# The taps of four convolution tiles, worked during the attention, moved from VectorE to GpSimd in a hybrid decoder layer

## Chip, cores and metric

The program runs on the 8 NeuronCores of one Trainium2 chip, the same program on every core with other data. The metric is the device time of the slowest core in microseconds (us), taken as the median of several executions.

## What is computed

One decoder layer with two parallel mixers that share one input projection. The part that matters here is the second mixer, a gated causal convolution of width 3 over the sequence, next to the attention with its three branches:

```python
def short_conv(u, c_b, c_c, conv_w, conv_b):
    v = c_c * u
    y = lax.conv_general_dilated(v, conv_w[:, None, :], window_strides=(1,), padding=[(CONV_K - 1, 0)], ...)
    return c_b * (y + conv_b)

    proj = rmsnorm(x, norm_g) @ w_in + b_in
    (q, kc, vc, ks, vs, kw, vw, g_nsa, z_attn, u, c_c, c_b, z_conv, g_merge) = jnp.split(proj, cuts, axis=-1)
    o_attn = gb[:, :, 0] * o_cmp + gb[:, :, 1] * o_sel + gb[:, :, 2] * o_win     # compressed, selected, window
    y_attn = (o_attn * jax.nn.silu(z_attn)) @ p_attn
    y_conv = (short_conv(u, c_b, c_c, conv_w, conv_b) * jax.nn.silu(z_conv)) @ p_conv
    y = gm[:, :, 0] * y_attn + gm[:, :, 1] * y_conv
    return x + y @ w_o                                                           # then a final rmsnorm
```

Batch 4, sequence 2048, width 2048, 16 heads of 128 in 4 groups. A core holds half of the tokens of one batch element (1024 tokens) and all 2048 channels of the convolution.

## The kernel before, in words

**Stages.** The input is normalised and transposed (to about 110 us), the keys and values of the compressed branch are made, then comes the attention of the 4 head groups (about 340 to 863 us), and after it the gates, the other convolution tiles, the two output projections and the last one (to 1901 us). TensorE is busy almost throughout, since the projections that are still due are cut into pieces and put between the attention's matmuls.

**Units and items.** The attention runs over 32 units: unit `u` is head group `u // 8` and query tile `u % 8` (128 queries, 4 heads). A unit has between 4 and 21 items, one for each 128 keys of the window branch and of the selected branch (`unit_items`, window items first). There are 432 items, numbered through; units 24 to 31, the last group, are items 324 to 431. For item `it` TensorE makes the scores of item `it + 2`, then a piece of a projection (`fill`), then the product of the probabilities of item `it` with the values (`values`). ScalarE takes the exponential of each score tile into one of three tiles `pT`. Then one of three things releases `values(it)`: an edge item, where causality or the window cuts through the tile, is cut by GpSimd (`cut`, an affine select over 128x512, semaphore `s_cut`); an item of the selected branch is masked by VectorE (`mask`, a TENSOR_TENSOR with `keep`, semaphore `s_msk`); any other needs the exponential alone. Edge items are numbers 0, 2 and 5 of a unit in the large units. GpSimd also cuts the compressed scores of the next unit (`cmp_cut`), for which `cmp_values` on TensorE waits.

**Convolution tiles.** The convolution has 16 tiles of 128 channels. Tiles 0 to 3 (`CONV_EARLY = 2` pairs) are made during the attention's last group: their projections `u`, `cc` and `cb` are the fill of that group, in chunks of 16 matmuls into the two banks 2 and 7. ScalarE writes `u` into `ub`, VectorE multiplies by `cc` as it evicts it (`conv`, line 998), and when the third `cc` chunk of a tile is there, `conv_step(tile, k)` works the taps, in six steps: k = 0 scales the 2 halo columns (line 1022), k = 1 makes tap 0 with the bias over all 1024 columns into `yb` (line 1029), k = 2 to 5 add tap 1 and tap 2, each in two halves of 512 columns, by one SCALAR_TENSOR_TENSOR (line 1034). Each step counts `s_cv` up by one. `conv` of a `cb` chunk (line 1004) waits for the last step and evicts `cb` times the sum. The planner puts the third `cc` chunk of tiles 0 to 3 at items 339, 346, 396 and 406 (`conv_from`); one step is issued per item from there.

**Queues.** Every engine runs its instructions in the order in which its program issues them. GpSimd's program, per item: the cut of item `it + 2` if it is an edge item, `cmp_cut` of the next unit where due, then the loads of weight panels whose slot has come free (`load`, two DMA issues of 256 KB to 512 KB each, which wait for `s_mm`). VectorE's program, per item: the convolution step of that item, the chain of the next unit's selection (`chain_step`, which ends in the transposed choice that SyncE sends out and back into `keep`), the results of the unit (`finish_step`), the mask of item `it + 2`, the evictions.

## Time and profile before

| | us |
|---|---|
| median of 3 executions, slowest core | 1904.88 |
| lowest and highest of the 3 | 1903.05, 2128.15 |
| the profiled execution, its time | 1902.97 |
| the profiled execution, span of the slowest core (core 0) | 1901.2 |
| spans of the 8 cores in it | 1897.0 to 1901.2 |

The span runs from the first to the last instruction that the profiler recorded on a core; 1.8 us of the profiled execution lie around it. All times below are microseconds from the span's start on core 0. The granted clock of TensorE is 0.995 or 0.996 on all cores, so they can be compared. The profile's page gives each engine's busy time as a share of the span and in 40 slices of 47.5 us; the attention's last group lies in slices 16 to 19.

### The profile page before, as it was taken

Reading aid. Unit: us, or ns where it says so; the run is one execution under the profiler, and the core shown is the slowest. Engines: PE = TensorE matmul, PEld = TensorE weight load, DVE = VectorE, ACT = ScalarE, POOL = GpSimd, SP = SyncE. Lnnn points to the kernel's source line nnn. Section 1 sums busy time; section 2 is a strip of 40 time slices with the busy share of each in tenths; the row PEclk is TensorE's granted clock in tenths of the full one; section 3 lists DMA queues with packets and bytes.
Section 4 is the critical chain, followed back from the end, with each engine's and each line's share of the span. In section 5 each row is a group of like instructions: output and inputs, shape, how many; then the busy total and the mean of one; then the engine's idle time right before and its main releaser. Section 6 shows DMA issues by size and latency. Waiting matters only on the chain.

```text
span 1901.2 us, 32433 instructions; the slowest of 8 cores (1897.0 to 1901.2 us)
## 1 busy us (share of the span) xinstructions
PE 1840.9 (97%) x11756; PEld 1049.0 (55%) x11802; DVE 625.3 (33%) x1624; ACT 562.8 (30%) x945; POOL 279.7 (15%) x356
## 2 busy tenths in 40 slices
PE   4999999999999999999999999999999999999998
PEld 3444475575585586554445555555444444444687
DVE  5330014554555556662113322333011111111235
ACT  4321215656656655652120111000111000111013
POOL 0101103113113112121111111111111111111200
PEclk9999999999999999999999999999999999999999
DMA  9927735325225324467576665766667576666973
GB/s 223 224 40 75 73 36 57 43 38 54 40 40 55 37 43 50 65 87 89 67 85 71 75 81 68 84 70 74 82 71 84 67 83 72 78 78 95 240 109 155
DMA packets 250697, 155.00 MB, mean 82 GB/s; under 512 B 44848, under 2 KB 242992, under 8 KB 247344
## 3 DMA queue, kind: packets, MB, share of 16 engines
q0 software_dynamic: 235616, 109.55, 52.0%
q1 hardware_dynamic: 14928, 43.38, 7.5%
q8 instruction: 99, 1.62, 0.3%
q14 instruction: 54, 0.44, 0.1%
HBM read 253.85 MB, written 8.59 MB: 138 GB/s over the span
## 4 chain that ended last, share of the span: by engine, by line
PE 91%; DMA 3%; DVE 2%; issue 2%; ACT 1%; POOL 1%; SPq 0%; DVEq 0%; ACTq 0%; POOLq 0%
PE psum L396 90%; DMA sb_KV<-w_o 2%; PE psum L407 1%; DMA sb_R<-xctx 1%; DVE sb_hT L834 1%; DMA sb_keep<-sel 0%; POOL sb_pan L1158 0%; ACT sb_pT L732 0%; DVE sb_KV L1034 0%; DVE sb_R L825 0%; ACT sb_oc L711 0%; DVE sb_pT L988 0%; DVE sb_hT L1097 0%; DVE sb_KV L998 0%; ACT sb_ex L718 0%
## 5 line engine op out<-in xcount | busy, mean ns | idle before, releaser
L396 PE MATMUL psum<-sb_hT,sb_pan 128*128 128x512 bf16 (+2 forms) x4062 | 872.4, 364 | 11.3 <-DVE sb_hT L834 8.0
L396 PEld LDWEIGHTS psum<-sb_hT,sb_pan 128*128 128x128 bf16 x4096 | 398.9, 98 | 397.7 <-issue 15.3
L396 PE MATMUL psum<-sb_hT,sb_KV 128*128 128x512 bf16 (+2 forms) x2044 | 407.1, 359 | 0.2
L396 PE MATMUL psum<-sb_R,sb_KV 128*128 128x512 bf16 (+1 forms) x1320 | 318.3, 348 | 2.9 <-ACT sb_pT L732 1.2
L396 PEld LDWEIGHTS psum<-sb_hT,sb_KV 128*128 128x128 bf16 x2048 | 199.8, 98 | 200.9
L653 ACT ACTIVATE sb_KV<-psum,sb_cA 128x512 f32<-128x512 f32 (+2 forms) x144 | 92.4, 642 | 689.7 <-PE psum L396 689.7
L732 ACT ACTIVATE sb_pT<-psum 128x512 bf16<-128x512 f32 x392 | 233.4, 597 | 205.3 <-PE psum L396 203.7
L1158 POOL DMA_DIRECT2D sb_pan<-w_in x116 | 102.2, 887 | 545.5 <-PE psum L396 510.0
L396 PE MATMUL psum<-sb_KV,sb_pT 128*128 128x129 bf16 x1728 | 168.8, 220 | 6.9 <-DVE sb_pT L988 3.7
L396 PEld LDWEIGHTS psum<-sb_KV,sb_pT 128*128 128x128 bf16 x1728 | 130.7, 98 | 70.4 <-issue 13.5
L396 PEld LDWEIGHTS psum<-sb_R,sb_KV 128*128 128x128 bf16 x1328 | 129.7, 98 | 71.2 <-issue 4.2
L1085 DVE TENSOR_TENSOR sb_KV<-psum,sb_KV 128x512 f32<-128x512 f32 x64 | 44.3, 692 | 372.3 <-PE psum L396 372.3
L396 PE MATMUL psum<-sb_pan,sb_hT 128*128 128x256 bf16 (+1 forms) x1152 | 135.7, 263 | 0.5 <-DVE sb_gsig L887 0.5
L988 DVE TENSOR_TENSOR sb_pT<-sb_pT,sb_keep 128x512 bf16<-128x512 bf16 x240 | 101.7, 424 | 92.0 <-ACT sb_pT L732 75.1
L396 PEld LDWEIGHTS psum<-sb_pan,sb_hT 128*128 128x128 bf16 x1152 | 103.2, 98 | 23.8 <-issue 0.5
L1167 POOL TENSOR_SCALAR_AFFINE_SELECT sb_pT<-sb_pT 128x512 bf16<-128x512 bf16 x88 | 57.7, 658 | 285.4 <-ACT sb_pT L732 285.4
L1158 POOL DMA_DIRECT2D sb_KV<-w_in x54 | 48.1, 895 | 298.3 <-PE psum L396 285.6
L998 DVE SCALAR_TENSOR_TENSOR sb_KV<-psum,sb_cA,sb_KV 128x390 f32<-128x390 f32 (+1 forms) x48 | 27.6, 577 | 124.4 <-PE psum L396 123.9
L881 DVE TENSOR_TENSOR sb_KV<-psum,sb_bv 128x256 bf16<-128x256 f32 x64 | 27.0, 422 | 80.1 <-PE psum L396 80.1
L1009 DVE TENSOR_TENSOR sb_hT<-sb_KV 128x512 bf16<-128x512 f32 x32 | 22.2, 693 | 92.7 <-ACT sb_KV L653 92.7
L793 ACT ACTIVATE sb_KV<-sb_hT 128x1024 f32<-128x1024 f32 x14 | 14.8, 1059 | 113.5 <-DVE sb_hT L1107 112.9
L1107 DVE TENSOR_TENSOR sb_hT<-psum,sb_hT 128x256 f32<-128x256 f32 x64 | 26.7, 424 | 64.2 <-PE psum L396 64.2
(111 smaller groups left out, 1037.5 us busy)
## 6 DMA issues: line engine op xcount, KB each, us to landing
sb_pan<-w_in POOLq DMA_DIRECT2D x82, 512.0 KB, 10.0
sb_KV<-w_in POOLq DMA_DIRECT2D x54, 512.0 KB, 9.6
sb_R<-xctx SPq DMA_DIRECT2D x8, 1024.0 KB, 8.2
sb_KV<-xctx SPq DMA_DIRECT2D x8, 1024.0 KB, 14.0
sb_pan<-w_in POOLq DMA_DIRECT2D x32, 256.0 KB, 8.6
sb_pan<-p_conv POOLq DMA_DIRECT2D x16, 512.0 KB, 9.9
sb_KV<-p_attn POOLq DMA_DIRECT2D x16, 512.0 KB, 10.0
sb_hT<-xctx SPq DMA_DIRECT2D x8, 1024.0 KB, 13.8
```

Of the source, the lines that this page charges most:

```text
L396: return pe.matmul(out, lhsT=lhsT, rhs=rhs, start=start, stop=stop, skip_group_check=True)
L407: t = pe.transpose(out=pv[:, k8 * 128:(k8 + 1) * 128], in_=xn[tt % 2][:, kc * 128:(kc + 1) * 128], identity=ident[:])
L653: return act.activation(out=out, in_=psb[c.bank][:, 0:c.n], func=func, bias=bias)
L732: act.activation(out=pT[it % 3][:], in_=psb[n % 2][:, 0:512], func=AF.Exp, scale=SCALE).then_inc(s_sa, 1)
L881: dve.tensor_tensor(out=vals[:, c.ci, :, c.tile, 0:128], in0=psb[c.bank][:, 0:256].rearrange("p (w d) -> p w d", w=2), in1=bvv[:, c.ci, :, :],
L988: dve.tensor_tensor(out=p, in0=p, in1=keep[:, u % 2, kt, :].unsqueeze(1).to_broadcast([128, 4, 128]), op=ALU.min).then_inc(s_msk, 1)
L998: dve.scalar_tensor_tensor(out=sl, in0=psb[c.bank][:, 0:c.n], scalar=bias_col("cc", c.tile), in1=sl, op0=ALU.add, op1=ALU.mult).then_inc(s ...
L1009: dve.tensor_tensor(out=ycT[:, c.tile, c.t0:c.t0 + 512], in0=yt[:, c.t0:c.t0 + 512], in1=zs[c.ci], op=ALU.mult).then_inc(s_cv, 1)
L1085: dve.tensor_tensor(out=sl, in0=psb[c.bank][:, 0:c.n], in1=sl, op=ALU.mult).then_inc(s_ed, 1)
L1107: dve.tensor_tensor(out=sl, in0=psb[c.bank][:, 0:256], in1=sl, op=ALU.add).then_inc(s_ed, 1)
L1158: pool.dma_start(out=pan[p.slot][:, half * 8:half * 8 + 8, col:col + n], in_=v[:, half * 8:half * 8 + 8, :]).then_inc(landed, 16)
L1167: pool.affine_select(out=p, in_=p, pattern=[[0, 4], [1 if lo else -1, 128]], compare_op=ALU.is_ge, fill=0.0, base=0 if lo else -1, channel ...
```

## The change

The six steps of `conv_step` for tiles 0 to 3 leave VectorE's program inside the attention and are issued by GpSimd, from a `conv_step` of its own, at the same items 339 to 344, 346 to 351, 396 to 401 and 406 to 411. On GpSimd a half tap is no longer one instruction but two: a TENSOR_SCALAR that writes the product into `bv` (a tile whose first use is over by then), and a TENSOR_TENSOR that adds it to `yb`, with the new semaphore `s_part` between them. Since all half taps share the one product tile, each step waits for the one before it. Tiles 4 to 15 still have their taps on VectorE. In GpSimd's program the steps stand behind the cuts of their item and ahead of its loads.

```diff
--- before.py
+++ after.py
@@ -288,7 +288,7 @@
         d_keep = [sem("d_keep%d" % i) for i in range(2)]
         s_za, s_cv, s_my = sem("s_za"), sem("s_cv"), sem("s_my")
         s_fsq, s_frs, s_fsc = sem("s_fsq"), sem("s_frs"), sem("s_fsc")
-        s_lg, s_ls = sem("s_lg"), sem("s_ls")
+        s_lg, s_ls, s_part = sem("s_lg"), sem("s_ls"), sem("s_part")
 
 
         order = [8 * a + 2 * c + b for a in range(2) for b in range(2) for c in range(4)]
@@ -1036,9 +1036,6 @@
 
             chain(0)
             for it, (u, j) in enumerate(items):
-                for tile in range(2 * CONV_EARLY):
-                    if 1 <= it - conv_from[tile] <= 5:
-                        conv_step(tile, it - conv_from[tile])
                 for k in range(5):
                     if selects(u) and selects(u + 1) and cmp_values_at(u, j - 1 - k):
                         chain_step(u + 1, k)
@@ -1052,8 +1049,6 @@
                         both_values(i)
                     elif chunks[i].seg in ("cc", "cb"):
                         conv(i)
-                        if chunks[i].seg == "cc" and chunks[i].ci == 2:
-                            conv_step(chunks[i].tile, 0)
                 if cmp_values_at(u, j) and not (selects(u) and selects(u + 1)):
                     chain(u + 1)
                 if not selects(u) and it == win_end[u] - 1:
@@ -1176,6 +1171,29 @@
                                    base=128 * (2 * qt + 1) - 31, channel_multiplier=-16).then_inc(s_cut, 1)
 
 
+            def conv_step(tile, k):
+                ut, yt = ub[tile % 2], yb[tile % 4]
+                cw = lambda k: cA[:, CA_CW + 3 * tile + k:CA_CW + 3 * tile + k + 1]
+                uv = ut.rearrange("p (s w) -> p s w", w=130)
+                yv = yt.rearrange("p (s w) -> p s w", w=128)
+                if k == 0:
+                    pool.wait_ge(s_ed, ed_at[index["cc", tile, 2]])
+                    pool.tensor_scalar(out=ut[:, 0:2], in0=ut[:, 0:2], scalar1=cA[:, CA_HV:CA_HV + 1], scalar2=None,
+                                       op0=ALU.mult).then_inc(s_cv, 1)
+                    return
+                pool.wait_ge(s_cv, cv_at[tile, (0, 0, 1, 2, 3, 4)[k]])
+                if k == 1:
+                    pool.tensor_scalar(out=yv, in0=uv[:, :, 0:128], scalar1=cw(0),
+                                       scalar2=cA[:, CA_CB + tile:CA_CB + tile + 1], op0=ALU.mult,
+                                       op1=ALU.add).then_inc(s_cv, 1)
+                else:
+                    tap, half = k // 2, slice(k % 2 * 4, k % 2 * 4 + 4)
+                    pv = bv[:, 0:512].rearrange("p (s w) -> p s w", w=128)
+                    pool.tensor_scalar(out=pv, in0=uv[:, half, tap:tap + 128], scalar1=cw(tap), scalar2=None,
+                                       op0=ALU.mult).then_inc(s_part, 1)
+                    pool.wait_ge(s_part, 4 * tile + k - 1)
+                    pool.tensor_tensor(out=yv[:, half, :], in0=pv, in1=yv[:, half, :], op=ALU.add).then_inc(s_cv, 1)
+
             upto = index["vv", 7, 0]
             k = 0
             while after[k] is None or after[k] < upto:
@@ -1193,6 +1211,9 @@
                     cut(it + 2)
                 if cmp_at(u, j):
                     cmp_cut(u + 1)
+                for tile in range(2 * CONV_EARLY):
+                    if 0 <= it - conv_from[tile] <= 5:
+                        conv_step(tile, it - conv_from[tile])
                 for i in filled(u, j):
                     upto = i + 1
                 while k < len(panels) and after[k] is not None and after[k] < upto:
```

The first place is GpSimd's queue from item 334 to item 358 (units 26 to 28); L1167 is `cut`, L1175 `cmp_cut`, L1158 a panel's load. Before:

```order
L1167 AFFINE_SELECT sb_pT<-sb_pT 128x512 x2
L1175 AFFINE_SELECT sb_ex<-sb_ex 127x512
L1167 AFFINE_SELECT sb_pT<-sb_pT 128x512 x2
L1158 DMA sb_pan<-w_in 128x8x256 x2
L1167 AFFINE_SELECT sb_pT<-sb_pT 128x512
L1175 AFFINE_SELECT sb_ex<-sb_ex 127x512
L1167 AFFINE_SELECT sb_pT<-sb_pT 128x512 x3
```

Now the same queue from the cut of item 347 to the cut of item 352, where L1162 is `cut`, L1170 `cmp_cut`, L1153 a load, L1181 the step k = 0, L1186 k = 1, L1192 a product and L1195 a sum. Ahead of the first row stand all six steps of tile 0:

```order
L1162 AFFINE_SELECT sb_pT<-sb_pT 128x512
L1181 TENSOR_SCALAR sb_KV<-sb_KV,sb_cA 128x2
L1153 DMA sb_pan<-w_in 128x8x256 x2
L1162 AFFINE_SELECT sb_pT<-sb_pT 128x512
L1186 TENSOR_SCALAR sb_KV<-sb_KV,sb_cA 128x1024
L1170 AFFINE_SELECT sb_ex<-sb_ex 127x512
L1192 TENSOR_SCALAR sb_bv<-sb_KV,sb_cA 128x512
L1195 TENSOR_TENSOR sb_KV<-sb_bv,sb_KV 128x512
L1192 TENSOR_SCALAR sb_bv<-sb_KV,sb_cA 128x512
L1195 TENSOR_TENSOR sb_KV<-sb_bv,sb_KV 128x512
L1162 AFFINE_SELECT sb_pT<-sb_pT 128x512
```

The cuts of items 347, 349 and 352 and the compressed cut of unit 28 now have steps of tile 0 or tile 1 ahead of them.

The second place is GpSimd's queue from item 395 to the end of the attention (units 30 and 31). Before:

```order
L1167 AFFINE_SELECT sb_pT<-sb_pT 128x512
L1158 DMA sb_pan<-w_in 128x8x256 x2
L1158 DMA sb_KV<-w_in 128x8x256 x2
L1167 AFFINE_SELECT sb_pT<-sb_pT 128x512 x3
L1158 DMA sb_pan<-w_in 128x8x256 x2
```

Now, from step k = 0 of tile 3 at item 406 to the cut of item 413; all steps of tile 2 stand ahead of it:

```order
L1181 TENSOR_SCALAR sb_KV<-sb_KV,sb_cA 128x2
L1153 DMA sb_pan<-w_in 128x8x256 x2
L1153 DMA sb_KV<-w_in 128x8x256 x2
L1186 TENSOR_SCALAR sb_KV<-sb_KV,sb_cA 128x1024
L1192 TENSOR_SCALAR sb_bv<-sb_KV,sb_cA 128x512
L1195 TENSOR_TENSOR sb_KV<-sb_bv,sb_KV 128x512
L1162 AFFINE_SELECT sb_pT<-sb_pT 128x512
L1192 TENSOR_SCALAR sb_bv<-sb_KV,sb_cA 128x512
L1195 TENSOR_TENSOR sb_KV<-sb_bv,sb_KV 128x512
L1192 TENSOR_SCALAR sb_bv<-sb_KV,sb_cA 128x512
L1195 TENSOR_TENSOR sb_KV<-sb_bv,sb_KV 128x512
L1162 AFFINE_SELECT sb_pT<-sb_pT 128x512
```

The cut of item 411 now stands behind four loads' issues and two steps, the cut of item 413 behind two steps more.

The third place is VectorE's queue behind the last `cc` eviction of tile 0 (item 339), with the masks (L988) and the selection's chain of unit 27 (L906 to L933). Before:

```order
L998 SCALAR_TENSOR_TENSOR sb_KV<-psum,sb_cA,sb_KV 128x260
L1022 TENSOR_SCALAR sb_KV<-sb_KV,sb_cA 128x2
L1029 TENSOR_SCALAR sb_KV<-sb_KV,sb_cA 128x1024
L906 TENSOR_SCALAR sb_sm<-sb_oc 128x4
L909 RECIPROCAL sb_sm<-sb_sm 128x4
L911 TENSOR_TENSOR sb_sm<-sb_sm,sb_gsig 128x4
L988 TENSOR_TENSOR sb_pT<-sb_pT,sb_keep 128x512
L1034 SCALAR_TENSOR_TENSOR sb_KV<-sb_KV,sb_cA 128x512
L914 TENSOR_TENSOR sb_oc<-sb_oc,sb_sm 128x4x32
L917 TENSOR_REDUCE sb_imp<-sb_oc 128x32
```

Now:

```order
L998 SCALAR_TENSOR_TENSOR sb_KV<-psum,sb_cA,sb_KV 128x260
L906 TENSOR_SCALAR sb_sm<-sb_oc 128x4
L909 RECIPROCAL sb_sm<-sb_sm 128x4
L911 TENSOR_TENSOR sb_sm<-sb_sm,sb_gsig 128x4
L988 TENSOR_TENSOR sb_pT<-sb_pT,sb_keep 128x512
L914 TENSOR_TENSOR sb_oc<-sb_oc,sb_sm 128x4x32
L917 TENSOR_REDUCE sb_imp<-sb_oc 128x32
```

The steps are gone from between the masks and the chain; nothing else changes its order there. TensorE's and ScalarE's queues are as before.

## Rows read from the trace of the kernel before

**Rows 1.** The page: busy time of TensorE and GpSimd, the clock in 40 slices.
```profile
PE 1840.9 (97%) x11756; PEld 1049.0 (55%) x11802; DVE 625.3 (33%) x1624; ACT 562.8 (30%) x945; POOL 279.7 (15%) x356
PEclk9999999999999999999999999999999999999999
```
**Rows 2.** TensorE's waits from 745 to 775 us: total, times, longest.
```profile
PE psum L396 <- DVE sb_KV L998: 1.6, 1, 1.6
PE psum L396 <- DVE sb_pT L988: 0.9, 2, 0.5
```
**Rows 3.** VectorE's groups, 745 to 862 us: busy, mean ns | idle before.
```profile
L988 DVE TENSOR_TENSOR sb_pT<-sb_pT,sb_keep 128x512 bf16<-128x512 bf16 x59 | 24.8, 422 | 18.3 <-ACT sb_pT L732 14.9 <-ACT sb_pT L729 2.1 <-DMA sb_keep<-sel 0.9
L1034 DVE SCALAR_TENSOR_TENSOR sb_KV<-sb_KV,sb_cA 128x512 f32<-128x512 f32 x16 | 12.1, 769 | 0.1
L1029 DVE TENSOR_SCALAR sb_KV<-sb_KV,sb_cA 128x1024 f32<-128x1024 f32 x4 | 3.7, 927 | 0.3
```
**Rows 4.** GpSimd's groups over the whole span, shapes kept apart.
```profile
L1158 POOL DMA_DIRECT2D sb_pan<-w_in x116 | 102.2, 887 | 545.5 <-PE psum L396 510.0 <-DMA sb_KV<-xctx 28.6 <-DMA sb_R<-xctx 6.6
L1167 POOL TENSOR_SCALAR_AFFINE_SELECT sb_pT<-sb_pT 128x512 bf16<-128x512 bf16 x88 | 57.7, 658 | 285.4 <-ACT sb_pT L732 285.4
L1133 POOL TENSOR_SCALAR_AFFINE_SELECT sb_ident<-sb_ident 128x128 bf16<-128x128 bf16 x1 | 0.3, 289 | 0.1
```
**Rows 5.** GpSimd and VectorE in order of time, 716 to 732 us.
```profile
718.50 0.65 DVE L959 TENSOR_TENSOR sb_sm<-sb_sm,sb_gsig 128x4 f32<-128x4 f32 x1
721.73 0.16 DVE L959 TENSOR_TENSOR sb_sm<-sb_sm,sb_gsig 128x4 f32<-128x4 f32 x1
...
718.50 0.63 POOL L1175 TENSOR_SCALAR_AFFINE_SELECT sb_ex<-sb_ex 127x512 bf16<-127x512 bf16 x1
724.25 1.19 POOL L1167 TENSOR_SCALAR_AFFINE_SELECT sb_pT<-sb_pT 128x512 bf16<-128x512 bf16 x1 [5.12 <-ACT sb_pT L732]
...
724.26 0.69 DVE L936 TENSOR_TENSOR sb_oc<-sb_oc,sb_sm 128x512 f32<-128x512 f32 x1
```
**Rows 6.** VectorE in order of time around tiles 0 and 1: two evictions.
```profile
747.79 0.49 DVE L998 SCALAR_TENSOR_TENSOR sb_KV<-psum,sb_cA,sb_KV 128x260 f32<-128x260 f32 x1 [2.16 <-PE psum L396]
...
758.64 0.62 DVE L998 SCALAR_TENSOR_TENSOR sb_KV<-psum,sb_cA,sb_KV 128x390 f32<-128x390 f32 x1
```
**Rows 7.** TensorE in order of time, 759 to 768 us.
```profile
759.40 0.38 PE L396 MATMUL psum<-sb_hT,sb_pan 128*128 128x512 bf16 x1 [1.61 <-DVE sb_KV L998]
...
760.92 0.39 PE L396 MATMUL psum<-sb_KV,sb_pT 128*128 128x129 bf16 x4
...
763.32 0.39 PE L396 MATMUL psum<-sb_KV,sb_pT 128*128 128x129 bf16 x4
...
763.87 0.37 PE L396 MATMUL psum<-sb_vcb,sb_ex 127*128 127x161 bf16 x3
...
767.45 0.39 PE L396 MATMUL psum<-sb_KV,sb_pT 128*128 128x129 bf16 x4
```
**Rows 8.** VectorE and GpSimd in order of time, 835 to 840 us.
```profile
836.29 0.48 DVE L998 SCALAR_TENSOR_TENSOR sb_KV<-psum,sb_cA,sb_KV 128x260 f32<-128x260 f32 x1
...
835.86 1.78 POOL L1158 DMA_DIRECT2D sb_pan<-w_in  x2 [14.45 <-PE psum L396]
837.63 1.89 POOL L1158 DMA_DIRECT2D sb_KV<-w_in  x2
```
**Rows 9.** TensorE in order of time, 822 to 849 us.
```profile
828.98 0.39 PE L396 MATMUL psum<-sb_KV,sb_pT 128*128 128x129 bf16 x4 [0.49 <-DVE sb_pT L988]
...
831.11 0.39 PE L396 MATMUL psum<-sb_KV,sb_pT 128*128 128x129 bf16 x4 [0.70 <-DVE sb_pT L988]
...
840.68 0.39 PE L396 MATMUL psum<-sb_KV,sb_pT 128*128 128x129 bf16 x4 [0.35 <-DVE sb_pT L988]
...
843.04 0.39 PE L396 MATMUL psum<-sb_KV,sb_pT 128*128 128x129 bf16 x4 [0.90 <-DVE sb_oc L972]
...
845.22 0.39 PE L396 MATMUL psum<-sb_KV,sb_pT 128*128 128x129 bf16 x4
```

## The prediction, written before the changed kernel was run

> **What bounds the kernel now.** I read the page first. TensorE is busy for 1840.9 of 1901.2 us, GpSimd for 279.7, and the clock stays in the top tenth in all 40 slices [rows 1]. So the time is TensorE's work plus the few gaps between its instructions, and the change, which touches neither that work nor TensorE's queue, can count only by the gaps that it closes or opens. The stretches to read are items 339 to 352 (tiles 0 and 1, about 748 to 768 us) and items 396 to 416 (tiles 2 and 3, about 823 to 849 us).
>
> Then the waits in those stretches. In the first one TensorE waits 1.6 us once for a `cc` eviction and 0.9 us in two waits for masks [rows 2]. In the second it waits 0.49, 0.70 and 0.35 us for masks and 0.90 us for the results of unit 30, all on VectorE [rows 9]. GpSimd appears in neither. While this happens VectorE works off the steps that now go: 16 half taps of 769 ns and 4 first taps of 927 ns, together 12.1 + 3.7 = 15.8 us [rows 3]. The eviction that ends the 1.6 us wait starts at 758.64 and its matmuls had ended before; it was only queued behind steps [rows 6, 7]. These gaps, 1.6 + 0.9 + 1.2 + 0.35 + 0.90 = 4.95 us, are all that the removal can give.
>
> **What a step costs on GpSimd.** The trace shows no arithmetic of GpSimd over float32, so I work from its affine selects: 658 ns for 512 columns, 289 ns for 128 [rows 4]. That is 369 / 384 = 0.96 ns per column on top of 0.17 us. My estimates from it: product over 512 columns 0.66 us; sum over 512 columns, with two tensors to read, 0.17 + 2 x 0.49 = 1.15 us; step k = 1 over 1024 columns 1.15 us; step k = 0 0.17 us. For each wait of an instruction on the one before it I take 0.1 us. A half tap is then 0.66 + 0.1 + 1.15 + 0.1 = 2.0 us and a tile 0.27 + 1.25 + 4 x 2.0 = 9.5 us, where VectorE needed about 4. Four tiles add 38 us to GpSimd.
> Bounds: the sum might read its two tensors at once, a half tap then costs two selects and the waits, 1.5 us. From above: the select moves bf16 and the taps float32, twice the bytes, so each column could cost 1.92 ns: product 1.15, sum 2.1, k = 1 2.1, a half tap 3.45 us. I take 2.0, whose columns cost what the only row has.
>
> **The two engines in each other's way.** Twice the trace shows it. At 724.25 a GpSimd select and VectorE's L936 start together; L936 takes its 0.69 us, the select 1.19 instead of 0.64, so 0.55 more. At 718.50 VectorE's L959 over 4 columns takes 0.65 us beside a select of 0.63, and 0.16 where GpSimd is idle [rows 5]. So each VectorE instruction with two tensors in SBUF costs GpSimd its length less 0.14 us. During the steps of tile 0 that is five masks of 0.42 us, one L936 and a few short ones of the chain: 5 x 0.28 + 0.55 + about 0.3 = 2.3 us; the same for tile 2; for tile 3, 0.6 us ahead of the cut of item 411 and 0.4 behind it; for tile 1 nothing, as there are no masked items.
>
> **Tiles 0 and 1, times of the trace before.** The last `cc` eviction of tile 0 ends at 747.79 + 0.49 = 748.3 [rows 6]. Steps from 748.4, 9.5 + 2.3 us: GpSimd is free at 760.2, the cut of item 347 done at 760.95 (0.65 and 0.1 for the wait). TensorE came to `values(347)` at 760.92 after its 1.61 us wait [rows 7]; that wait is gone, so it comes at 759.3 and stands until 760.95. The gain of 1.6 is spent: sum 0. Behind the cut come step k = 0 of tile 1 and two issues of a load at 0.887 us [rows 4]; both have what they wait for by then. Cut of item 349 done at 763.65, wanted at 763.32: +0.3. Step k = 1, then the compressed cut, done at 765.55; `cmp_values` of unit 28 wanted it at 763.87 + 0.3: +1.4. Steps k = 2 and 3, 4.0 us, then the cut of item 352, done at 770.2, wanted at 767.45 + 1.7: +1.05 [rows 7]. The other two steps meet no cut. The 0.9 us of mask waits behind it go [rows 2], since TensorE now comes 2.75 us later and VectorE has fewer steps ahead of the masks. Sum of tiles 0 and 1: 0.3 + 1.4 + 1.05 - 0.9 = +1.85 us.
>
> **Tile 2.** From 823.4 to about 835.3 no cut is due, so its 9.5 + 2.3 us lie beside TensorE's matmuls; if this cover were gone they would count as in tile 0. The mask waits of 0.49 and 0.70 us go: -1.2 us [rows 9].
>
> **Tile 3.** The eviction ends at 836.77 [rows 8]. Step k = 0 to 837.05; then the four issues that took 1.78 + 1.89 = 3.67 us [rows 8], to 840.7; k = 1 to 841.95; k = 2 with 0.6 for VectorE to 844.55; cut of item 411 done at 845.3. Before, `values(411)` began at 843.04 behind 0.35 and 0.90 us of waits that go [rows 9]: net +2.25. Then k = 3 and 4 (4.0 + 0.4) and the cut of item 413, done at 850.35; `values(413)` began at 845.22 [rows 9], now wanted at 847.5: +2.9. The cut of item 416 comes behind one step and is in time. Sum: +5.15 us.
> The loads of the step's item are later by one step at most in both places, and their panels are wanted only many items later: nothing.
>
> **The sum.** 1.85 - 1.2 + 5.15 = +5.8 us on the profiled execution's 1902.97 us gives 1908.8. The median of the runs lies 1.9 above that execution, so I forecast 1910.7 against 1904.88. The same walk through the queue with the bounds: half tap 1.5 us gives -0.9 - 1.2 + 3.65 = +1.6 us, 1906.5; float32 cost gives +12.5 (tiles 0, 1) - 1.2 + 16.4 (tile 3) = +27.7, 1932.6.
>
> **Rivals.**
> A, not slower: GpSimd keeps up. If a half tap costs about what VectorE needs for it (0.77 us, rows 3), every cut of the list comes in time or nearly, and only the closed gaps count: 1904.9 - 4.95 = 1899.9. For it: GpSimd is idle for 85% of the span. Against: its select over 512 columns alone costs 0.66. It decides from a half tap below about 1.2 us.
> B, slower by the masks: the blocking of rows 5 falls on VectorE. GpSimd now runs one instruction behind the other; each of the masks and chain steps of two tensors can be held for a whole sum. Eight such in tile 0, each held 1.15 us, are 9.2 us, and VectorE has 4.0 us of removed steps to pay for them; what its idle time does not take shows as late masks. I put 2.5 us on each of tiles 0 and 2 and 1 us on tile 3: +6 on top of the forecast, 1916.7. For it: the 0.65 us of L959. Against: a mask is due about two items after its exponential, and a hold ends with one instruction.
> The Trainium skill bears on B (SBUF - State Buffer, Who interferes with whom): GpSimd and a VectorE instruction with two SBUF inputs take turns on a shared port as under an exclusive lock, and the one that issues second is blocked fully. By that rule every mask that meets a GpSimd step is held to its end, which is B's price; the 1.19 and the 0.65 us bear it out, and how many masks meet a step no row shows.
> C, slower: GpSimd at float32 cost, each cut late by two steps of 3.45 us, 1932.6 as above. It decides once a half tap passes 3 us. For it: twice the bytes. Against: nothing in the trace but that 0.96 ns is the pace of one select.
> The Trainium skill speaks against C (GPSIMD Engine Reference, Performance versus the Vector engine): it has a float32 sum of two tensors at 4497 ns for 2048 columns, by which I estimate 1.1 us for 512. With that price the sum is the forecast's; no run here shows it yet.
> D: the same mechanism at over twice the forecast's price, a half tap of some 4.3 us or more, adds more than 38 us.
> E: TensorE's longer stalls lower its clock. In this trace it stood 1.61 us at 757.8 [rows 7] with the clock in the top tenth [rows 1]; I give it little, and count it with D.
>
> **Chances.** Forecast 0.45, A 0.13, B 0.17, C 0.20, D and E 0.05. The likeliest is 1910.7. The range goes from 1902 (between A and the lower bound) to 1932 (C's whole price). A change of over 2% either way, about what a measurement of this kernel can tell from no change, is 38 us: faster needs gaps that are not there, 0.01; slower is D and E, 0.05; the rest within 2%, 0.94.
>
> **What would show it right or wrong.** In the changed kernel's trace: GpSimd's sum near 1.15 us and product near 0.66; its busy time up by about 38 us and VectorE's down by about 16; TensorE's waits for `sb_pT` and `sb_ex` from GpSimd's selects at 760, 765, 770, 845 and 850 us, the largest at tile 3; no 1.6 us wait for L998. The step on prices is wrong if the sum is under 0.8 or over 1.6 us. The step on covers is wrong if tile 2 shows a wait, the step on masks if waits for L988 grow. It is all wrong if the time moves by more than the bounds while these rows are as forecast.

## The result, and the profile after

The changed kernel takes 1922.39 us (median of 4 executions, 1922.31 to 1922.67) against 1903.78 of the kernel before on the same chip (1903.05 to 1904.88): the ratio is 1.0097, 95% interval 1.0078 to 1.0117, so +18.6 us. The forecast was 1910.7; the time lies within the range and within 2%, but the loss is three times the 5.8 us that were worked out. Executions in which a die was disturbed by a lower clock are left out of every time and comparison below, so that of the memset experiment two remain.

The page of the changed kernel, on its slowest core, busy time of each engine, share of the span and instructions, answers to [rows 1]:

```profile
PE 1849.5 (96%) x11756; PEld 1052.5 (55%) x11802; DVE 620.5 (32%) x1600; ACT 562.5 (29%) x945; POOL 331.5 (17%) x396
PEclk9999999999999999999999999999999999999999
```

Three things stand in it. GpSimd is busy for 51.8 us more, where 38 were forecast. VectorE is busy for only 4.8 us less, where about 16 were forecast, although the 15.8 us of steps of [rows 3] are gone: some 11 us of its time went into instructions that took longer, among them the masks, 494 ns on average against 422. And TensorE is busy for 8.6 us more over the same 11756 matmuls, which the forecast's sum had at nothing. Its 40 digits for the clock hide why: a slice is 48 us. The list of the cores shows it a little (core 0's span, and mean granted clock); before, every core had 0.995 or 0.996:

```profile
core 0: 1920.7 us, clock 0.990
```

The masks on VectorE, 740 to 885 us, answer to [rows 3]:

```profile
L988 DVE TENSOR_TENSOR sb_pT<-sb_pT,sb_keep 128x512 bf16<-128x512 bf16 x60 | 29.4, 494 | 33.5 <-ACT sb_pT L732 17.9 <-ACT sb_pT L729 15.5
```

GpSimd's groups, 700 to 900 us, the shapes kept apart (busy us, mean ns | idle before):

```profile
L1192 POOL TENSOR_SCALAR sb_bv<-sb_KV,sb_cA 128x512 f32<-128x512 f32 x16 | 25.6, 1603 | 2.0 <-POOL sb_KV L1195 1.5 <-POOL sb_KV L1186 0.5
L1195 POOL TENSOR_TENSOR sb_KV<-sb_bv,sb_KV 128x512 f32<-128x512 f32 x16 | 20.5, 1282 | 2.4
...
L1186 POOL TENSOR_SCALAR sb_KV<-sb_KV,sb_cA 128x1024 f32<-128x1024 f32 x4 | 5.4, 1355 | 0.4 <-POOL sb_KV L1181 0.4
...
L1181 POOL TENSOR_SCALAR sb_KV<-sb_KV,sb_cA 128x2 f32<-128x2 f32 x4 | 1.2, 294 | 2.8 <-DVE sb_KV L998 2.8
```

Read the first line against the third. The product alone (L1192) takes 1.60 us for 512 columns; the first tap (L1186), a product and a sum in one instruction, takes 1.36 us for twice the columns. The product, priced at 0.66 us, is the surprise among the prices: the sum of two tensors (1.28) and the first tap (1.36, and 1.22 where nothing else runs) are near their prices of 1.15.

TensorE's waits on the same core, 735 to 885 us (total, times, longest), answer to [rows 2, 9]:

```profile
PE psum L396 <- POOL sb_pT L1162: 16.8, 4, 7.6
PE psum L396 <- DVE sb_pT L988: 1.2, 3, 0.7
```

The seven waits for VectorE that the prediction summed to 4.95 us are gone. The 1.2 us that remain, at 879 to 881 us, stood in the kernel before as well. New are four waits for GpSimd's causal cuts, in order of time:

```profile
762.79 0.59 PE L396 MATMUL psum<-sb_KV,sb_pT 128*128 128x129 bf16 x4 [4.46 <-POOL sb_pT L1162]
...
774.21 0.59 PE L396 MATMUL psum<-sb_KV,sb_pT 128*128 128x129 bf16 x4 [2.55 <-POOL sb_pT L1162]
...
854.90 0.59 PE L396 MATMUL psum<-sb_KV,sb_pT 128*128 128x129 bf16 x4 [7.60 <-POOL sb_pT L1162]
...
861.49 0.39 PE L396 MATMUL psum<-sb_KV,sb_pT 128*128 128x129 bf16 x4 [2.15 <-POOL sb_pT L1162]
```

They are `values(347)`, `(352)`, `(411)` and `(413)`: each of these four was named in the prediction as late or just reached, and the largest is at tile 3, as it said. GpSimd's order around the largest shows what a due instruction stands behind (the first line is VectorE's eviction, for which step k = 0 of tile 3 waits, the second the last sum of tile 2):

```profile
842.75 0.48 DVE L998 SCALAR_TENSOR_TENSOR sb_KV<-psum,sb_cA,sb_KV 128x260 f32<-128x260 f32 x1
...
844.43 1.44 POOL L1195 TENSOR_TENSOR sb_KV<-sb_bv,sb_KV 128x512 f32<-128x512 f32 x1
845.84 0.30 POOL L1181 TENSOR_SCALAR sb_KV<-sb_KV,sb_cA 128x2 f32<-128x2 f32 x1
846.08 1.87 POOL L1153 DMA_DIRECT2D sb_pan<-w_in  x2
847.93 1.77 POOL L1153 DMA_DIRECT2D sb_KV<-w_in  x2
849.71 1.22 POOL L1186 TENSOR_SCALAR sb_KV<-sb_KV,sb_cA 128x1024 f32<-128x1024 f32 x1
851.09 1.56 POOL L1192 TENSOR_SCALAR sb_bv<-sb_KV,sb_cA 128x512 f32<-128x512 f32 x1 [0.17 <-POOL sb_KV L1186]
852.80 1.26 POOL L1195 TENSOR_TENSOR sb_KV<-sb_bv,sb_KV 128x512 f32<-128x512 f32 x1
854.02 0.63 POOL L1162 TENSOR_SCALAR_AFFINE_SELECT sb_pT<-sb_pT 128x512 bf16<-128x512 bf16 x1
```

The cut (L1162) waits for nothing of its own; it is queued behind four load issues and three steps of tile 3, and the release of TensorE at 854.90 comes 0.25 us after its end. The three steps themselves began late: the eviction had ended at 843.23, but GpSimd was on tile 2 until 845.87. Tile 2 took 15.3 us (from 830.61) where 11.8 were forecast, and by this order 2.6 of the 7.60 us are its overrun. A half tap is 1.56 + 0.17 + 1.26 + 0.17 = 3.2 us alone and 1.60 + 1.28 + 0.34 = 3.2 by the means, where 2.0 was the estimate.

The `x4` matmuls of the list above take 0.59 us behind the three waits at 762.79, 774.21 and 854.90, and 0.39 at 861.49 and everywhere before [rows 7, 9]. The windows of that core (us; busy of PE, PEld, DVE, ACT and POOL, each with its count; PEclk; DMA share; GB/s) say the same of longer stretches:

```profile
760.00:764.00 4.00, 1.21 (x6) 0.80 (x7) 0.19 (x1) 0.04 (x1) 3.85 (x6) 0.55 0.03 9
764.00:770.00 6.00, 5.97 (x32) 2.91 (x31) 0.40 (x1) 3.24 (x7) 5.84 (x6) 0.73 0.99 97
...
774.00:780.00 6.00, 5.79 (x35) 3.40 (x36) 3.56 (x7) 2.28 (x4) 5.53 (x4) 0.72 0.03 5
...
854.00:858.00 4.00, 3.10 (x14) 1.73 (x15) 0.00 (x0) 0.60 (x1) 3.68 (x5) 0.50 1.30 146
...
862.00:866.00 4.00, 4.00 (x19) 1.90 (x18) 1.57 (x2) 1.28 (x2) 2.74 (x3) 0.60 0.40 56
```

0.50 is the lower of the two levels, 1.2 GHz: from 854 to 858 TensorE ran at it throughout, and 0.55 to 0.73 are stretches with parts at either. So the accounts of this core close to within 1 us: 16.8 - 4.95 = +11.8 us of waits and +8.6 us of slower matmuls are 20.4, beside 19.5 us more of span. By this account the 18.6 us are about 11.8 of waits and some 7 of clock.

### The profile page after: what moved, and what is told of

Same layout as the page of the kernel before. It is cut to its first block, busy times and chain, and to the rows that moved or that the text cites. A ratio compares the mean times of both kernels' runs of the same rounds, so it can differ in the third digit from the quotient of the medians.

```text
span 1920.7 us, 32465 instructions; the slowest of 8 cores (1916.8 to 1920.7 us)
## 1 busy us (share of the span) xinstructions
PE 1849.5 (96%) x11756; PEld 1052.5 (55%) x11802; DVE 620.5 (32%) x1600; ACT 562.5 (29%) x945; POOL 331.5 (17%) x396
## 4 chain that ended last, share of the span: by engine, by line
PE 91%; POOL 3%; DMA 2%; issue 2%; ACT 1%; DVE 1%; SPq 0%; DVEq 0%; ACTq 0%; POOLq 0%
PE psum L396 91%; POOL sb_bv L1192 1%; DMA sb_KV<-xctx 1%; DMA sb_pan<-w_in 1%; POOL sb_KV L1195 1%; POOL sb_pan L1153 0%; PE psum L407 0%; DMA sb_R<-xctx 0%; ACT sb_pT L732 0%; POOL sb_KV L1186 0%; DVE sb_hT L834 0%; POOL sb_pT L1162 0%; ACT sb_oc L711 0%; DVE sb_hT L1092 0%; ACT sb_ex L718 0%
## 5 line engine op out<-in xcount | busy, mean ns | idle before, releaser
L1153 POOL DMA_DIRECT2D sb_pan<-w_in x116 | 102.4, 891 | 530.0 <-PE psum L396 495.2
L988 DVE TENSOR_TENSOR sb_pT<-sb_pT,sb_keep 128x512 bf16<-128x512 bf16 x240 | 105.9, 442 | 107.3 <-ACT sb_pT L732 78.6
L1162 POOL TENSOR_SCALAR_AFFINE_SELECT sb_pT<-sb_pT 128x512 bf16<-128x512 bf16 x88 | 57.5, 656 | 261.3 <-ACT sb_pT L732 261.3
L1153 POOL DMA_DIRECT2D sb_KV<-w_in x54 | 47.8, 891 | 298.8 <-PE psum L396 286.0
L998 DVE SCALAR_TENSOR_TENSOR sb_KV<-psum,sb_cA,sb_KV 128x390 f32<-128x390 f32 (+1 forms) x48 | 27.7, 577 | 124.6 <-PE psum L396 124.1
```

The source lines that it names most:

```text
L988: dve.tensor_tensor(out=p, in0=p, in1=keep[:, u % 2, kt, :].unsqueeze(1).to_broadcast([128, 4, 128]), op=ALU.min).then_inc(s_msk, 1)
L998: dve.scalar_tensor_tensor(out=sl, in0=psb[c.bank][:, 0:c.n], scalar=bias_col("cc", c.tile), in1=sl, op0=ALU.add, op1=ALU.mult).then_inc(s ...
L1153: pool.dma_start(out=pan[p.slot][:, half * 8:half * 8 + 8, col:col + n], in_=v[:, half * 8:half * 8 + 8, :]).then_inc(landed, 16)
L1162: pool.affine_select(out=p, in_=p, pattern=[[0, 4], [1 if lo else -1, 128]], compare_op=ALU.is_ge, fill=0.0, base=0 if lo else -1, channel ...
```

## The experiments

**The form of the product.** Why does the product take 1.60 us: float32, the addressing, the place of the weight, or the form with one operation? The kernel keeps the change's places and gives the products of the half taps other forms, most of them once:

```diff
-pool.tensor_scalar(out=pv, in0=src, scalar1=cw(tap), scalar2=None, op0=ALU.mult)
+tile 0: tap offset 0 | scalar2=0.0, op1=add | scalar2=b1, op1=add | one contiguous row
+tile 1: scalar1=0.5 | 0.5 and 0.0, op1=add | op0=add | tensor_copy
+tile 2: 1024 columns | tensor_tensor with the weight broadcast | op1=mult by 1.0 | tensor_tensor
+tile 3: op1=max with 1.0 | unchanged x3
```

> The first instruction of each of the 16 half taps on GpSimd takes another form, and the taps are not computed as they should be (other factors, other operations). Theory F (the form): a TENSOR_SCALAR with one operation is what is slow on GpSimd, since k = 1 does two operations on 1024 columns in 1.18 us when alone and the one-operation product takes 1.56 us for 512. Then every form with two operations costs about 0.65 us for 512 columns, and all forms with one operation cost about 1.56, whatever the offset of the input (tap 0 or contiguous), and a product as TENSOR_TENSOR with a broadcast factor costs the sum's 1.27 us. Rival P (the place): the input's offset by one or two columns, or the product tile, makes it slow; then the form with offset 0 and the contiguous one cost about 0.65 us and two operations at the same offset still 1.56.

GpSimd's groups, 740 to 885 us:

```profile
L1221 POOL TENSOR_SCALAR sb_bv<-sb_KV,sb_cA 128x512 f32<-128x512 f32 x3 | 4.7, 1564 | 0.2 <-POOL sb_KV L1224 0.2
...
L1211 POOL TENSOR_SCALAR sb_bv<-sb_KV,sb_cA 128x1024 f32<-128x1024 f32 x1 | 2.9, 2929 | 0.2 <-POOL sb_KV L1186 0.2
L1219 POOL TENSOR_SCALAR sb_bv<-sb_KV,sb_cA 128x512 f32<-128x512 f32 x1 | 2.0, 2006 | 0.2 <-POOL sb_KV L1186 0.2
L1207 POOL TENSOR_SCALAR sb_bv<-sb_KV,sb_cA 128x512 f32<-128x512 f32 x1 | 1.8, 1787 | 0.0
...
L1201 POOL TENSOR_SCALAR sb_bv<-sb_KV,sb_cA 128x512 f32<-128x512 f32 x1 | 1.6, 1562 | 0.2 <-POOL sb_KV L1224 0.2
L1203 POOL TENSOR_SCALAR sb_bv<-sb_KV 128x512 f32<-128x512 f32 x1 | 1.5, 1488 | 0.0
...
L1215 POOL TENSOR_SCALAR sb_bv<-sb_KV,sb_cA 128x512 f32<-128x512 f32 x1 | 0.7, 697 | 0.2 <-POOL sb_KV L1224 0.2
L1197 POOL TENSOR_SCALAR sb_bv<-sb_KV,sb_cA 128x512 f32<-128x512 f32 x1 | 0.7, 692 | 0.2 <-POOL sb_KV L1224 0.2
```

With mult and add 0.0 (L1197) or mult and mult by 1.0 (L1215) the product takes 0.69 to 0.70 us (one with the bias added from SBUF took 1.01); with one operation 1.49 to 1.79, whether it is mult or add (L1207), with the weight from SBUF or as a constant (L1203), strided or contiguous (L1201); and it grows with the columns (L1211). The 1.01 began while an L936 of VectorE still ran, for 0.37 us, so it is probably no price of the bias. Two operations do not help by themselves, which the expectation had not: mult and max (L1219) took 2.01, with VectorE idle beside it. A plain copy took 0.61. So it is the form, and neither the bytes nor the addressing. The time of this mixed kernel, 1917.85 in its one execution, tells nothing more.

**The change with two operations in the product.** This separates the price of the product from all else of the change.

```diff
-                       scalar1=cw(tap), scalar2=None, op0=ALU.mult).then_inc(s_part, 1)
+                       scalar1=cw(tap), scalar2=0.0, op0=ALU.mult, op1=ALU.add).then_inc(s_part, 1)
```

> The change with the product as multiply and add of zero, otherwise the same. Theory F: product 0.65 us, half tap 2.3 us with its waits instead of 3.15; TensorE's four waits for cuts shrink from 16.8 us to about 12, the largest below 6 us, less time at the lower clock; time about 1914 us. Rival P, or a rival by which VectorE's accesses stretch GpSimd's steps: the half tap stays above 2.9 us and the time at 1920 to 1923.

1910.33 against 1903.05: ratio 1.0037 (1.0020 to 1.0054), +7.3 us. Of the 18.6 us, 11.3 hang on the form of this one instruction, whose mean fell from 1603 to 743 ns. That is more than the 8 us or so of the expectation, which left TensorE about 12 us of waits for cuts. TensorE's waits on the profiled core, 735 to 885 us:

```profile
PE psum L396 <- POOL sb_pT L1162: 6.8, 4, 3.7
PE psum L396 <- DVE sb_pT L988: 2.3, 4, 1.1
PE psum L396 <- DVE sb_KV L998: 1.8, 1, 1.8
PE psum L396 <- POOL sb_ex L1170: 1.3, 1, 1.3
```

Two lines are new beside those of the changed kernel. The compressed cut is late by 1.3 us, as the prediction had it (+1.4). And the wait for the eviction L998 is back, 1.8 us, which was counted as removed: VectorE had no taps ahead of it now, but L936 and a mask beside GpSimd's steps took 1.77 and 1.36 us, where they take 0.69 and 0.42 [rows 5, 3]. On every core the clock fell once, behind a wait of 3.7 us, on seven of them for 3.4 us. Tile 2 was over at 837.84 on core 0, ahead of the eviction of tile 3 (839.12), so its overrun is gone too.

**Neither engine does the taps.** How much is there to gain, and what do the semaphores and places cost alone? This kernel leaves the taps of tiles 0 to 3 out.

```diff
-                if k == 1: ...
-                else: ...
+                pool.tensor_scalar(out=yt[:, 2 * k:2 * k + 2], in0=ut[:, 2 * k:2 * k + 2], scalar1=cw(0),
+                                   scalar2=None, op0=ALU.mult).then_inc(s_cv, 1)
```

> Steps k = 1 to 5 on GpSimd shrunk to one product over 2 columns each, so tiles 0 to 3 lack their taps; everything else as in the changed kernel. Theory (only the queue counts): TensorE's waits for VectorE close, 4.95 us in all, and no cut is late: 1904.3 - 5 = 1899.4 us, no fall of the clock between 750 and 866 us. Rival (the steps' place or their semaphores cost by themselves, or the loads behind them): 1904 us or more.

1898.03 against 1903.05: ratio 0.9972 (0.9961 to 0.9984), -5.0 us. The gaps that VectorE's taps leave in the kernel before are worth about the 4.95 us of the prediction. TensorE still waits 1.0 and 0.4 us for cuts behind load issues, which the expectation had not, so by my estimate what can be won is up to 1.4 us more; no clock fell.

**Only tile 2 on GpSimd.** Is its place without a due cut free, as the prediction took it?

```diff
+POOL_TILES = (2,)     # tiles 0, 1 and 3 stay on VectorE, where they were
```

> Only tile 2 on GpSimd in the change's form, tiles 0, 1 and 3 on VectorE as before. Theory (a step costs only where a cut stands behind it): tile 2 has no cut behind it for 14 us, TensorE's 0.49 and 0.70 us waits for masks go, nothing is added: 1903 us, within 2 us of before. Rival B (the shared port makes masks late): TensorE's waits for masks grow in this stretch, to several us in all, and the time is 1906 or more.

1903.10 against 1903.05: ratio 1.0003 (0.9993 to 1.0013), nothing. No cut is late, and the two mask waits (0.49 and 0.70 us, [rows 9]) are gone. In their place is one of 1.47 us. In order of time, TensorE at the wait:

```profile
839.34 0.39 PE L403 MATMUL psum<-sb_KV,sb_pT 128*128 128x129 bf16 x4 [1.47 <-DVE sb_pT L995]
```

and VectorE and GpSimd ahead of it:

```profile
837.72 1.47 DVE L995 TENSOR_TENSOR sb_pT<-sb_pT,sb_keep 128x512 bf16<-128x512 bf16 x1
...
837.40 1.51 POOL L1207 TENSOR_TENSOR sb_KV<-sb_bv,sb_KV 128x512 f32<-128x512 f32 x1
```

The mask, 0.42 us by itself, started 0.32 us after GpSimd's sum did and ended 0.28 us after it; the sum, 1.27 by itself, took 1.51. The cover held against late cuts and leaked through VectorE. On this core and on two more (cores 1 and 3) the clock then fell for 3.4 us, although the wait was only 1.47 us, with one of 0.46 at 841.06 behind it; on the other five it held behind 1.41 to 1.46 us:

```profile
841.00:845.00 4.00, 3.94 (x17) 1.68 (x18) 3.55 (x14) 0.93 (x2) 2.83 (x4) 0.57 0.85 80
```

TensorE's busy time on core 0 rose by 1.7 us with it. Between 820 and 850 us its waits fell from 2.44 [rows 9] to 1.93 us, so on this core the clock took back more than the gaps gave.

**The change with its loads moved.** Four load issues stand between k = 0 and k = 1 of tile 3 and cost 3.64 us ahead of the cut of item 411. Here both loads come after it.

```diff
+HOLD = {31: 412, 32: 412}       # load number: first item that may issue it
-while k < len(panels) and after[k] is not None and after[k] < upto:
+while k < len(panels) and after[k] is not None and after[k] < upto and it >= HOLD.get(k, 0):
```

> The changed kernel with the two panel loads of item 406 (four DMA issues, 3.6 us of GpSimd's queue) moved behind the cut of item 413. Theory (the cut of item 411 is late by all that stands ahead of it in GpSimd's queue): TensorE's wait at values(411) goes from 7.6 to about 4.0 us and the time falls by 3.6 us and a little for the clock: about 1918 us. Rival (the wait is set by the taps' own chain behind the last cc eviction, or by VectorE): the wait stays above 6.5 us and the time at 1921 to 1923.

1921.82 against 1902.79: ratio 1.0101 (1.0087 to 1.0115), +19.0 us, as slow as the change. TensorE's waits in this place, on core 0, the slowest:

```profile
851.87 0.59 PE L404 MATMUL psum<-sb_KV,sb_pT 128*128 128x129 bf16 x4 [4.18 <-POOL sb_pT L1175]
...
858.45 0.39 PE L404 MATMUL psum<-sb_KV,sb_pT 128*128 128x129 bf16 x4 [2.14 <-POOL sb_pT L1175]
...
865.71 0.39 PE L404 MATMUL psum<-sb_KV,sb_pT 128*128 128x129 bf16 x4 [3.61 <-POOL sb_pT L1175]
```

The first wait fell by 3.4 us, as expected; then the issues stood ahead of the cut of item 416, whose wait is new: 7.60 + 2.15 became 4.18 + 2.14 + 3.61. The expectation missed because it followed the loads away from one cut and not to the next. With half taps of 3.2 us GpSimd showed no slack at any of the three cuts.

**The steps placed between the cuts**, with the product in one operation and in two. If late cuts are the cause, steps that are laid where the next cut is far should remove them.

```diff
+HOLD = {28: 350, 31: 412, 32: 418}
+POOL_STEPS = {339: [(0, 0)], 340: [(0, 1)], ... 346: [(0, 5)], 348: [(1, 0), (1, 1)], 351: [(1, 2)], ...
+              396: [(2, 0)], ... 407: [(3, 1)], 410: [(3, 2)], 415: [(3, 3)], 416: [(3, 4)], 417: [(3, 5)]}
-for tile in range(2 * CONV_EARLY): ...
+for tile, step in POOL_STEPS.get(it, ()):
+    conv_step(tile, step)
```

> All taps on GpSimd in the change's form, but the steps moved between the cuts: step 5 of tile 0 behind the cut of item 347, the steps of tile 1 behind the compressed cut of unit 28 and the cut of item 352, tile 3's steps split around the cuts of items 411, 413 and 416, three loads later. Theory Q (late cuts and the clock that falls behind them are the loss): only the cut of item 347 is still late, by about 2.5 us, the clock stays at its upper level from 100 us to the end, time about 1904 us. Rival B (VectorE's held instructions are a main part of the loss): as long as GpSimd has its 50 us of steps the time stays above 1910.

> The same places with the two-operation product. Theory Q: no cut is late, the gaps on VectorE close, up to the 5.5 us that the run without taps gave; some 2 us of it are taken back by VectorE's instructions held at the shared port: about 1900 us, a little faster than before. Rival B: VectorE's held masks and evictions cost as much as its freed time gives: 1903.5 or more.

With one operation: 1910.22 against 1902.79, ratio 1.0041 (1.0028 to 1.0055), +7.4 us. Placing saves 11 us, but the expectation missed: it had one late cut, that of item 347 by 2.5 us, and 1904 us. The slow product made five cuts late by 8.0 us in all on the profiled core. At item 347 it was 1.3 us; the largest, 3.7, came behind the steps of tile 1, and behind it the clock fell for 3.4 us. With two operations: 1903.53, ratio 1.0007 (0.9997 to 1.0016), +0.7 us. No cut is late any more and no clock falls. None of the 5.0 us that were to be had came, about 4 us less than I expected: TensorE waits 6.2 us for VectorE from 735 to 885 us, as in the kernel before (3.7 + 1.6 + 0.9):

```profile
PE psum L405 <- DVE sb_pT L997: 4.0, 7, 1.1
PE psum L405 <- DVE sb_KV L1007: 2.2, 1, 2.2
```

VectorE and GpSimd in order of time, ahead of the eviction for which TensorE waits 2.2 us:

```profile
751.34 1.37 DVE L997 TENSOR_TENSOR sb_pT<-sb_pT,sb_keep 128x512 bf16<-128x512 bf16 x1 [0.30 <-ACT sb_pT L741]
...
755.76 1.77 DVE L945 TENSOR_TENSOR sb_oc<-sb_oc,sb_sm 128x512 f32<-128x512 f32 x1
...
751.15 1.27 POOL L1209 TENSOR_TENSOR sb_KV<-sb_bv,sb_KV 128x512 f32<-128x512 f32 x1
...
755.71 1.27 POOL L1209 TENSOR_TENSOR sb_KV<-sb_bv,sb_KV 128x512 f32<-128x512 f32 x1
```

Each of the two begins just after a sum has begun and ends some 0.3 to 0.55 us after that sum: 1.37 for a mask of 0.42, 1.77 for a product of 0.69. So 2.0 us of VectorE's time go here ahead of an eviction that TensorE waits for.

**Memsets in place of products and sums.** Theory: the holds come from GpSimd's reads of SBUF. Rival: any long GpSimd instruction, or the semaphores, hold VectorE. The same placed kernel, with each product and each sum replaced by a memset that reads nothing:

```diff
-pool.tensor_scalar(out=pv, in0=uv[:, half, tap:tap + 128], ...).then_inc(s_part, 1)
+pool.memset(bv[:], 1.0).then_inc(s_part, 1)
 pool.wait_ge(...)
-pool.tensor_tensor(out=yv[:, half, :], in0=pv, in1=yv[:, half, :], op=ALU.add).then_inc(s_pc, 1)
+pool.memset(bv[:], 0.0).then_inc(s_pc, 1)
```

> The placed two-operation version with each product and each sum replaced by a memset of 1024 float32 columns, so GpSimd is busy in the same places without reading SBUF; the half taps are not computed. Theory S (VectorE is held by GpSimd's reads): the holds go, L936 back at 0.69 us where x7 has 1.77, masks at 0.42 us, no wait of TensorE for the 2.2 us eviction; time within 1 us of the run without taps, about 5 us below before, as long as a memset lasts no more than about 1.3 us. Rival (any GpSimd instruction holds VectorE, or the holds don't matter and the lost 5 us are GpSimd's queue): L936 stays above 1 us, or time stays near 1903.

The two executions took 1897.58 and 1898.20 us, the kernel before 1904.50 (-6.6 us); too few for a ratio, but about the time with no taps at all, 1898.03. VectorE's groups, 740 to 885 us, first with the memsets, then of the placed kernel with two operations:

```profile
L997 DVE TENSOR_TENSOR sb_pT<-sb_pT,sb_keep 128x512 bf16<-128x512 bf16 x60 | 25.6, 427 | 22.5 <-ACT sb_pT L741 17.9 <-ACT sb_pT L738 3.8
...
L945 DVE TENSOR_TENSOR sb_oc<-sb_oc,sb_sm 128x512 f32<-128x512 f32 x5 | 3.4, 684 | 0.0
```

```profile
L997 DVE TENSOR_TENSOR sb_pT<-sb_pT,sb_keep 128x512 bf16<-128x512 bf16 x60 | 32.9, 552 | 18.1 <-ACT sb_pT L741 14.7 <-ACT sb_pT L738 3.1
...
L945 DVE TENSOR_TENSOR sb_oc<-sb_oc,sb_sm 128x512 f32<-128x512 f32 x5 | 5.6, 1117 | 0.0
```

GpSimd was about as busy in both (two memsets of 0.95 us and their waits, 2.1 us, against 2.3 a half tap). The masks took 427 ns against 552, their length of [rows 3], and L945 684 against 1117: 7.3 + 2.2 us of VectorE's time, which went with the reads.

**The taps on VectorE, spread over other items.** The other way to close the 4.95 us: leave the engine and move the time.

```diff
 # kernel before, conv_step on VectorE; its steps by this table instead of one per item from conv_from[tile]
+TAP_STEPS = {339: [(0, 0)], 345: [(0, 1)], 347: [(0, 2)], 348: [(0, 3)], ... 352: [(1, 0), (1, 1)],
+             356: [(1, 2)], ... 401: [(2, 0), (2, 1)], 402: [(2, 2)], ... 407: [(3, 0), (3, 1)], 411: [(3, 2)], ...}
```

> The kernel before with all taps on VectorE in one instruction each, but issued at other items: none between 340 and 344 and between 396 and 400, where the selection's chain runs, none at 408 to 410, where the unit's results are due; steps at 345 to 350, 352 to 359, 401 to 407 and 411 to 414. Theory (the 4.95 us of gaps are VectorE's order, not its load): most of the gaps close, 1899 to 1900 us, a ratio near 0.998. Rival (VectorE is short of time there, so work must leave it): the same waits come back elsewhere and the time stays within 1 us of before.

1901.28 against 1904.50: ratio 0.9982 (0.9973 to 0.9991), -3.2 us, the only full version faster than the kernel before, though short of the 1899 to 1900 us expected. TensorE's waits, core 0, 735 to 885 us; of the 4.95 us one wait of 1.1 is left, and the 1.2 are the three at the end. On core 7, the slowest, two mask waits of 1.11 and 1.48 us came on top:

```profile
PE psum L400 <- DVE sb_pT L992: 1.2, 3, 0.7
PE psum L400 <- DVE sb_oc L976: 1.1, 1, 1.1
```

Each against the kernel before in its own comparison:

```
no taps at all                                  -5.0 us
taps on VectorE, spread                         -3.2
tile 2 alone on GpSimd, one operation            0.0
taps on GpSimd, placed, two operations          +0.7
taps on GpSimd, change's places, two operations +7.3
taps on GpSimd, placed, one operation           +7.4
the change                                     +18.6
```

## Why the prediction came out as it did

**What bounds, and what the removal gives: right.** 4.95 us by the rows, 5.0 with the taps gone; all seven waits closed in the changed kernel.

**The price of a half tap: wrong, and this is the step that failed.** The term was "product over 512 columns 0.66 us", carried over from the affine select by columns. It measured 1.60, and 0.74 on average (0.69 alone) when only the form was changed. The rest of the price held: sum 1.28 for 1.15, first tap 1.22 alone for 1.15, k = 0 0.29 for 0.17, waits 0.17 for 0.1. A half tap was 3.2 us for 2.0. With the product at that price the same change measured +7.3 us beside the forecast's +5.8, though part of that agreement is luck: there the holds of VectorE cost 1.8 us that the forecast had as a gain, and the clock fell once, which it had at nothing. The sum of two tensors is what the Trainium skill leads one to expect (GPSIMD Engine Reference, Performance versus the Vector engine): from its 4497 ns for 2048 columns I estimated 1.1 us, and 1.28 was measured.

**Who is held: wrong.** The prediction charged GpSimd 2.3 us each for tiles 0 and 2 and 1.0 for tile 3, for VectorE's instructions in its way. By the means against the lone times (1.60 for 1.56, 1.28 for 1.26, 1.36 for 1.22) its steps were stretched by 1.6 us in all four tiles. It was VectorE that was held, by some 11 us. This error made up for a part of the one on the price.

**Which cuts come late: right in place, wrong in size, with two misses.** The waits at items 347, 352, 411 and 413 came, with tile 3 the largest: 4.46, 2.55, 7.60 and 2.15 us, where the walk had TensorE stand 1.65, 1.05, 3.5 and 2.9. The predicted lateness of the cut of item 349 and of the compressed cut did not show in the changed kernel: TensorE had already stood for 4.46 us and ran at half level behind it, and so came later to both. At the lower price the compressed cut was late by 1.3 us, as forecast.

**Tile 2 is covered: it failed in the changed kernel.** No cut of its own stretch was late, but at the measured price tile 2 ran 2.6 us into tile 3's steps and lengthened the largest wait. Its own sum was put at -1.2 us; alone it measured 0.0, since a mask held for 1.47 us, and behind it the clock on three cores, took the gain back.

**Rival A** decided on a half tap below 1.2 us and never had a chance at 2.3, the cheapest real form that ran. **Rival C** had its condition, a half tap past 3 us, but its reason, twice the bytes, is refuted: float32 products at 0.69 us and sums at 1.28. Its time, 1932.6, also overstated: its walk took 2.1 us for the first tap, which took 1.36, 3.45 for a half tap of 3.2, and the holds of GpSimd that hardly came. **Rival B** is hidden in the changed kernel, whose only waits for VectorE are the old 1.2 us. The holds were there, some 11 us of VectorE's time; that none of them reached TensorE is probably because it stood longer for GpSimd in the same stretches and VectorE could catch up. Once the cuts are in time it is what decides: the placed kernel is 5.7 us behind the one without taps (+0.7 against -5.0), and the memsets, as busy but without reads, are not. This agrees with the Trainium skill (SBUF - State Buffer, Who interferes with whom), which says that a VectorE instruction with two inputs in SBUF contends with a GpSimd instruction that reads SBUF, not with one that only writes; the memsets are that case. The masks' 552 against 427 ns are its size here.

**Rival E, the clock, was under-weighed.** It was read off one wait of 1.61 us, behind which the clock held, and given "little". The forecast's own waits, 2.9 us in tile 3, were longer than anything that row could answer for. It made some 7 of the 18.6 us. The split is by accounts, as no run takes the clock's fall away and leaves the waits.

## What to carry to other kernels

On an engine's queue the price of work is what due instruction stands behind it: before an engine with 85% idle time is given steps, lay them between its due points and follow the moved issues to the next one. Price an operation by its exact form, above all on GpSimd, where one operation or two changed a pass from 1.6 to 0.7 us. Where the gaps come from work that stands at the wrong time, try another time on the same engine first: that gave -3.2 us, another engine for all the taps at best +0.7.

## What the runs showed of the hardware

- GpSimd over 128x512 float32: `tensor_scalar` with one operation 1.49 to 1.79 us, mult and add or mult and mult 0.62 to 0.70 where nothing held them, mult and max 2.01. Asking for more made it faster; why, no run shows.
- In the changed kernel TensorE fell to 1.2 GHz on every core behind the waits of 4.4 and 7.6 us. At item 352 it fell on the three cores that had stood for 2.42 to 2.55 us and held on the five that had stood for 1.85.
- The length of one wait does not decide it. The clock held behind 1.61 us [rows 7] and, in the placed kernel with two operations, behind 2.24 to 2.29 us on all eight cores. It fell on core 0 with tile 2 alone, where TensorE had stood for 1.47 and then 0.46 us. At item 413 it fell behind 2.15 us on core 0 and held behind 2.15 on cores 1 and 5.
- A VectorE mask of 0.42 us was held up to 1.47 us, and L936 of 0.69 up to 1.77, by GpSimd's instructions that read SBUF; memsets of 0.95 us held neither.
